# Two transformer blocks on one core: the second root of a norm moved behind the projections, and four places reordered

### Which function is being tuned?

```python
def rmsnorm(x, gain):
    x32 = x.astype(jnp.float32)
    y = x32 * lax.rsqrt(jnp.mean(x32 * x32, axis=-1, keepdims=True) + RMS_EPS)
    return (y * gain.astype(jnp.float32)).astype(x.dtype)

def first_block(x, mem, ...):
    h = token_mixer(rmsnorm(x, norm_mix_pre), ...)
    x = x + rmsnorm(h, norm_mix_post)
    h = memory_cross_attention(rmsnorm(x, norm_cross_pre), rmsnorm(mem, mem_norm), ...)
    x = x + rmsnorm(h, norm_cross_post)
    h = conv_glu_ffn(rmsnorm(x, norm_ffn_pre), ...)
    return x + rmsnorm(h, norm_ffn_post)

def conv_glu_ffn(xn, w_up, conv_w, conv_b, w_down):
    gate, up = jnp.split(xn @ w_up, 2, axis=-1)
    gate = causal_dwconv(gate, conv_w) + conv_b
    return (jax.nn.silu(gate) * up) @ w_down

def second_block(x, ...):
    h = x + hybrid_mixer(rmsnorm_2(x, norm_mix), ...)     # forgetting and sparse attention, gated branches
    h = h + peer_ffn(rmsnorm_2(h, norm_ffn), ...)         # 16,384 single-neuron experts, product keys
    return rmsnorm_2(h, norm_final)
```

### What does the change do?

At the norms 2 to 5 (before the cross attention, the feed-forward block, the second mixer and the experts) x is no longer multiplied by its reciprocal root before the transposes. The raw rows are transposed, scaled by the gain and rounded in halves of a tile, and tile 0 is transposed within the last products before. The reciprocal root, which is computed meanwhile, is applied to what the projections give: as a column where tokens lie on the partitions, or as a row (`root_T`, a transposed copy) where they lie along the free axis. The roots of the accumulators (`joint`) are taken from two half squares, and the residual is added in halves. Four places are reordered: the first rounding of the memory weights on ScalarE comes before the head norms; the first cross scores come between the two halves of the second query projection; the transposes of tile 0 of the forgetting outputs move one unit earlier in the attention; the sum of the gated branches and its transposes go by halves. In the feed-forward block VectorE scales gate and up by the row, and ScalarE does the rounding of the hidden values.

```diff
@@ PE: transposes and first projection of a norm
+            def tile_T(k, t):
+                for h in range(2):
+                    b = bank(("xn", k, t, h))
+                    pe.wait_ge(S("x_half"), 4 * (k - 2) + 2 * t + h + 1)
+                    for i in range(4):
+                        c = 4 * h + i
+                        ins = nc.tensor.transpose(b[:, i * P:(i + 1) * P], x[:, t, c * P:(c + 1) * P], ident)
+                    done(ins, ("xn", k, t, h))
+            def proj_unscaled(name, key, k, X=X2):
+                banks = [bank(name)[:, 0:T], bank((*name, 1))[:, 0:T]]
+                pe.wait_ge(S("xnh_ready"), 8 + 2 * (k - 1))
+                for j in range(2):
+                    q, r = piece(key, j)
+                    for c in range(KC):
+                        if j == 0:
+                            pe.wait_ge(S("xh_chunk"), 8 * (k - 2) + c + 1)
+                        wh, wl = part(r, lambda z: z[:, c * P:(c + 1) * P])
+                        ins = mm(banks[j], wh, X[0][:, c, :], start=c == 0, stop=False)
...
+                        mm(banks[j], wl, X[0][:, c, :], start=False, stop=False)
+                for j in range(2):
...
+                        ins = mm(banks[j], wh, X[1][:, c, :], start=False, stop=c == KC - 1)
...
+            def root_row(k):
+                pe.wait_ge(S("root_rows"), k - 2)
...
+                    ins = nc.tensor.transpose(acc[:, 0, 0, t * P:(t + 1) * P], root_rows[:, t, :], ident)
@@ PE: where they are called
-            norm_T(2)
-            proj_fresh(("cq", 0), ("cq", 0), 2)
-            proj_T(("cq", 1), ("cq", 1))
-            pe.wait_ge(S("cq_copied"), 2)
+            tile_T(2, 1)
+            proj_unscaled(("cq", 0), ("cq", 0), 2)
+            def first_scores():
+                pe.wait_ge(S("cq_copied"), 2)
+                score(len(ATT1))
+            proj_T(("cq", 1), ("cq", 1), X2, first_scores)
+            pe.wait_ge(S("cq_copied"), 3)
             attention(ATT2, len(ATT1))
...
-            proj_acc(3, [("down", i) for i in range(FC // 2)], (hidh, hidl), gated)
-            norm_T(4)
+            proj_acc(3, [("down", i) for i in range(FC // 2)], (hidh, hidl), gated, {(1, FC - 1): lambda: tile_T(4, 0)})
+            tile_T(4, 1)
...
+                        if i == len(units) - 2:
+                            tile_to_T(("ysT", 0), ofox, 0)
...
-                     {(1, 3): lambda: merged_T(0)})
-            proj_acc(6, [("wout", i) for i in range(4)], X2, merged, {(0, 2): lambda: merged_T(1)})
+                     {(1, 2): lambda: merged_T(0, 0), (1, 3): lambda: merged_T(0, 1)})
+            proj_acc(6, [("wout", i) for i in range(4)], X2, merged,
+                     {(0, 2): lambda: merged_T(1, 0), (0, 3): lambda: merged_T(1, 1), (1, 7): lambda: tile_T(5, 0)})
@@ ACT
             def acc_root(use, t):
-                act.wait_ge(S("acc_ready"), NT * (use - 1) + t + 1)
-                root_of(accf[:, t, :], t, rms, "acc_squared")
+                for n in range(2):
+                    act.wait_ge(S("acc_ready"), 4 * (use - 1) + 2 * t + n + 1)
+                    i = 2 * t + n
+                    link(A(squared[:, 0:512], acc[:, t, n, :], ACT.Square, accum_out=sbank[:, i:i + 1]), "acc_squared")
+                act.wait_ge(S("half_mean"), NT * (use - 1) + t + 1)
+                link(A(rms[:, t:t + 1], sbank[:, 2 * t + 1:2 * t + 2], ACT.Sqrt, scale=1.0 / DM, bias=half_mean[:, t:t + 1]),
+                     "rms")
             def joint_roots(use, key):
-                root_ready()
                 acc_root(use, 0)
                 feed(key)
-                x_root(use, 0)
                 acc_root(use, 1)
-                x_root(use, 1)
+            def tile_XH(k, g, X):
+                for t in range(NT):
+                    for h in range(2):
+                        b = got(act, ("xn", k, t, h))
+                        for i in range(4):
+                            c = 4 * h + i
+                            ins = A(X[:, c, t * P:(t + 1) * P], b[:, i * P:(i + 1) * P], ACT.Copy, scale=C(g, c))
...
+            feed(MEM[0])
             for k in range(2):
                 act.wait_ge(S("hn_ms"), k + 1)
@@ DVE
             def joint(use, key):
...
-                    link(tt(tmp, accf[:, t, :], gain, ALU.mult), "acc_free")
+                    link(tt(tmp[:, 0:512], acc[:, t, 0, :], gain[:, 0:512], ALU.mult))
+                    link(ts(half_mean[:, t:t + 1], sbank[:, 2 * t:2 * t + 1], 1.0 / DM, EPS, ALU.mult, ALU.add), "half_mean")
...
+                    link(tt(tmp[:, 512:DM], acc[:, t, 1, :], gain[:, 512:DM], ALU.mult), "acc_free")
                     inverse(t, rms)
-                    link(stt(out=x[:, t, :], in0=tmp, scalar=rstd[:, t:t + 1], in1=x[:, t, :], op0=ALU.mult, op1=ALU.add),
-                         "resid" if t else "resid_first")
-                    if t == 0:
-                        feed(key)
-                    normed_tile(x, rms_x, t)
+                    for h in range(2):
+                        half = slice(h * 512, (h + 1) * 512)
+                        link(stt(out=x[:, t, half], in0=tmp[:, half], scalar=rstd[:, t:t + 1], in1=x[:, t, half],
+                                 op0=ALU.mult, op1=ALU.add), "x_half")
+                    remainder(2 * SLOT_AT[key] + 2 + t, (2 * SLOT_AT[key] + 2 + t) % NR)
@@ DVE, feed-forward block
-                    dve.wait_ge(S("ff_gate"), f + 1)
-                    o, p = fa[:, f % 2, :], gpad[:, f % 2, :]
+                if f <= FC:
+                    g = f - 1
+                    o, p = fa[:, g % 2, :], gpad[:, g % 2, :]
+                    link(tt(p[:, 2:258], got(dve, ("up", g))[:, 0:T], root_T, ALU.mult), "dve_step" if g else "ffn_gate")
...
-                    link(tt(ht, fa[:, (f - 1) % 2, :], b[:, T:2 * T], ALU.mult))
-                    link(V.tensor_copy(hidh[:, f - 1, :], ht))
-                    link(tt(hidl[:, f - 1, :], ht, hidh[:, f - 1, :].bitcast(F32), ALU.subtract), "ffn_hidden")
+                    link(tt(ht[:, g % 2, :], fa[:, g % 2, :], b[:, T:2 * T] if g else b[:, 0:T], ALU.mult), "ffn_up")
+                    link(tt(ht[:, g % 2, :], ht[:, g % 2, :], root_T, ALU.mult), "ff_prod")
+                if f >= 3:
+                    g = f - 3
+                    dve.wait_ge(S("ff_hid"), g + 1)
+                    link(tt(hidl[:, g, :], ht[:, g % 2, :], hidh[:, g, :].bitcast(F32), ALU.subtract), "ffn_hidden")
```

More of the change, by code:

```diff
@@ L168, in attention @@
                 job(("score", u0 + i), "att_scaled")
+            if units is ATT3 and i == len(ATT3) - 2:
+                job(("ysT", 0), "ysT_ready")
             if units is ATT3 and i == 0:
@@ L184, in attention, with norm @@
             if units is ATT3 and i == len(ATT3) - 1:
-                job(("ysT", 0), "ysT_ready")
                 job(("ysT", 1), "ysT_ready")
-    def norm(k):
-        for c in range(4):
-            job(("xn", k, c), "xT_ready")
+    def norm(k, t=None):
+        for c in range(4) if t is None else range(2):
+            job(("xn", k, c) if t is None else ("xn", k, t, c), "xT_ready")
     norm(0)
@@ L227, in jobs @@
     job(("yT", 1), "yT_ready")
-    norm(2)
-    for i in range(2):
-        job(("cq", i), "cq_copied")
+    norm(2, 0)
+    norm(2, 1)
+    job(("cq", 0), "cq_copied")
+    job(("cq", 0, 1), "cq_copied")
+    job(("cq", 1), "cq_copied")
     attention(ATT2, len(ATT1))
     job(("coT", 1), "coT_ready")
[L233 to L236, removed]
+    norm(3, 0)
+    norm(3, 1)
+    job(("up", 0), "ffn_gate")
+    job(("up", 0, 1), "ffn_up")
+    job(("up", 1), "ffn_up")
+    for f in range(2, FC):
+        job(("up", f), "ffn_up")
+    norm(4, 0)
+    norm(4, 1)
     for i in range(7):
@@ L257, in jobs @@
         job(("mT", i), "mT_ready")
-    norm(5)
+    norm(5, 0)
+    norm(5, 1)
     for i in range(8):
         job(("pq", i), "pq_copied")
+        if i == 0:
+            job(("pq", 0, 1), "pq_copied")
     for t in range(NT):
@@ L392, in build @@
         hidh, hidl = (z.rearrange("p (k t) -> p k t", k=FC) for z in split("hid", pl, FC * T))
-        ht = pl.take(T)
+        ht = pl.take(2 * T).rearrange("p (k t) -> p k t", k=2)
         gpad = pl.take(2 * 258).rearrange("p (k t) -> p k t", k=2)
@@ L431, in build @@
         cand = pick.rearrange("p h k j -> p h (k j)")
+        UH, UL = (z.rearrange("p (c t) -> p c t", c=KC) for z in split("un", pl, KC * T))
+        xs = pl.take(KC * T).rearrange("p (c t) -> p c t", c=KC)
         rT = columns[:, 0:3 * T].rearrange("p (k t) -> p k t", k=3)
@@ L590, in proj_fresh, with proj_T @@
                 done(ins, name)
-            def proj_T(name, key):
+            def proj_T(name, key, X=X2, between=None):
                 b = bank(name).rearrange("p (k t) -> p k t", k=2)
                 for k in range(2):
+                    if k and between:
+                        between()
                     q, r = piece(key, k)
                     for c in range(KC):
```

(216 more changed lines are left out.)

153 lines of the change are left out of this document (89 added, 64 removed).

### What did one profiled run look like?

The page is one execution under the profiler, slowest core; times in us unless marked ns, Lnnn a source line. Parts: engine busy times, 40 slices in busy tenths (PEclk is TensorE's granted clock), DMA queues, the critical chain, the costliest instruction groups (busy, mean ns, idle before and its releaser), DMA issues.

```text
span 1566.0 us, 30024 instructions
## 1 busy us (share of the span) xinstructions
PE 1491.3 (95%) x10194; PEld 1378.2 (88%) x10194; DVE 1146.3 (73%) x2152; ACT 838.1 (54%) x1174; POOL 19.0 (1%) x25
## 2 busy tenths in 40 slices
PE   7998977999989999998999999999999999999998
PEld 6887966999869999878999999999988888889997
DVE  5767655788655566665499999999888888876665
ACT  7634555544456466654577666777633433334443
POOL 0000000000003000000000000000000000000000
PEclk9999988999999999999999999999999999999999
DMA  6452441555644532254476776444477777766553
GB/s 271 137 172 76 151 145 55 186 181 181 207 135 155 178 126 82 81 189 164 157 223 219 216 222 203 136 139 144 154 251 244 238 243 240 240 206 203 187 185 139
DMA packets 97494, 276.41 MB, mean 177 GB/s; under 512 B 10760, under 2 KB 37256, under 8 KB 96908
## 3 DMA queue, kind: packets, MB, share of 16 engines
q1 hardware_dynamic: 65664, 240.54, 47.2%
q10 hardware_dynamic: 31756, 34.88, 6.3%
HBM read 260.16 MB, written 16.26 MB: 177 GB/s over the span
## 4 chain that ended last, share of the span: by engine, by line
PE 81%; DVE 9%; ACT 5%; issue 2%; DMA 1%; PEld 0%; ACTq 0%; DVEq 0%; PEldq 0%
PE acc L1150 7%; PE acc L1154 7%; PE acc L1153 7%; PE ring L545 7%; PE ring L548 6%; PE ring L549 6%; PE acc L1072 5%; PE acc L1076 5%; PE acc L1077 5%; PE ring L1114 4%; PE acc L545 3%; PE acc L548 3%; PE acc L549 3%; DVE sb_halves L1728 3%; PE ring L1137 2%
## 5 line engine op out<-in xcount | busy, mean ns | idle before, releaser
L1728 DVE TENSOR_TENSOR sb_halves<-sb_raw,sb_halves 128x1024 fp32r<-128x1024 f32 x450 | 546.4, 1229 | 193.0 <-ACT sb_halves L1218 189.6
L1218 ACT ACTIVATE sb_halves<-sb_raw 128x1024 fp32r<-128x1024 f32 x450 | 469.7, 1058 | 316.0 <-PE acc L1150 167.3
L1072 PE MATMUL acc<-sb_XH,sb_halves 128*128 128x256 f32 x800 | 232.8, 291 | 4.6 <-ACT sb_early L1542 4.4
L545 PE MATMUL ring<-sb_XH,sb_halves 128*128 128x256 f32 x784 | 224.7, 287 | 3.1 <-DVE sb_halves L1728 3.1
L1077 PE MATMUL acc<-sb_XH,sb_halves 128*128 128x256 f32 x800 | 226.1, 283 | 0.0
L1076 PE MATMUL acc<-sb_XL,sb_halves 128*128 128x256 f32 x800 | 226.1, 283 | 0.0
L548 PE MATMUL ring<-sb_XL,sb_halves 128*128 128x256 f32 x784 | 223.5, 285 | 0.0
L549 PE MATMUL ring<-sb_XH,sb_halves 128*128 128x256 f32 x784 | 223.3, 285 | 0.0
L1150 PE MATMUL acc<-sb_halves,sb_coefh 128*128 128x512 f32 x512 | 200.3, 391 | 2.0 <-DVE sb_coefl L2278 2.0
L1153 PE MATMUL acc<-sb_halves,sb_coefh 128*128 128x512 f32 x512 | 200.0, 391 | 0.0
L1154 PE MATMUL acc<-sb_halves,sb_coefl 128*128 128x512 f32 x512 | 199.9, 390 | 0.0
(11 more groups left out here) (335 smaller groups left out, 2532.6 us busy)
## 6 DMA issues: line engine op xcount, KB each, us to landing
sb_raw<-wstream SPq DMA_DIRECT2D x450, 512.0 KB, 3.6
ahead<-sb_early ACTq DMA_DIRECT2D x100, 128.0 KB, 2.5
sb_area<-ahead ACTq DMA_DIRECT2D x98, 128.0 KB, 3.4
sb_area<-gains ACTq DMA_DIRECT2D x4, 512.0 KB, 4.4
sb_area<-consts SPq DMA_DIRECT2D x1, 1782.0 KB, 13.4
sb_area<-mem ACTq DMA_DIRECT2D x1, 1024.0 KB, 11.4
relvec<-relrow ACTq DMA_DIRECT2D x1, 1024.0 KB
sb_area<-keys ACTq DMA_DIRECT2D x1, 1024.0 KB, 5.5
```

What stands on the lines that cost most here:

```text
L545: ins = mm(out, w[0], x[0], start=first, stop=False)
L1072: ins = mm(o, w[0], XH[:, c, :], start=c == 0, stop=False)
L1218: A(hi[:, r, :], raw[:, r, :], ACT.Copy).then_inc(S("hi_ready"), 1)
L1728: tt(lo[:, r, :], raw[:, r, :], hi[:, r, :].bitcast(F32), ALU.subtract).then_inc(S("lo_ready"), 1)
```

### How long did it take before?

| | |
|---|---|
| median of 3 runs | 1563.71 us (1563.61 to 1568.01) |
| the profiled execution, own time and span | 1567.91 us, 1566.0 us |
| TensorE busy | 1491.3 us, 95% |
| VectorE busy | 1146.3 us, 73% |
| ScalarE busy | 838.1 us, 54% |
| chain that ended last | TensorE 81%, VectorE 9%, ScalarE 5% |
| mean granted TensorE clock | 0.979 |

### What was predicted before the run?

TensorE, busy for 95% of the span, sets the time. Gains of 20.5 us at the norms and 2.5, 2, 1 and 2 from reorderings sum to 28 us; less 1 us for VectorE, 1537 us is predicted, between 1525 and 1552.

### Faster or slower?

Change in run time: +0.81%.

The changed kernel takes 1577.46 us (median of 6 runs, 1574.55 to 1582.02), the kernel before 1563.82 us beside it: a ratio of 1.0081, 95% interval 1.0066 to 1.0097. It is slower by 0.8%, where 1537 us and faster had been forecast.

What follows compares the result with a forecast made beforehand.

Steps and rivals of the forecast that it cites:

- It just fits: Feed-forward tiles: VectorE's extra multiply (about 0.41 us) and dearer cast (+0.13 us) fit its 0.67 us idle; 1 us taken off.
- the norms: Four changed norms: new chain needs about 4 us, giving back about 5.5 us at each of three, 4 at the last: 20.5.
- the transposes of tile 0: At the changed norms: the first tile's transposes hide in the products before; counted within the norms' 20.5 us, no own size.
- the four places: Reorderings: cross scores give perhaps 2.5 us, forgetting outputs 2, gated sum 1, memory rounding 2.
- the slow clock: TensorE's slow clock after the holes: a little of it may go too; no size given.
- The way to the other side: Feed-forward block: VectorE does not fit, 22 tiles take 1.4 us more each, about 31 us, ending at 1567 us.

### Why was the prediction wrong?

A gain of 27 us had been forecast, and the kernel became 0.8% slower. The main cause is a loop in program order in the feed-forward block. The change gave ScalarE the rounding of the hidden values and put it ahead of the rounding of the next weight pieces. That rounding needs the products that VectorE makes at the end of a tile, and VectorE's next tile begins with the remainders of those same pieces. So the two engines worked in turn: a tile took 6.80 us instead of TensorE's 5.76, about 20 times, which makes up the 20.16 us that the tiles of the block lost in the trace. With only this one instruction moved one tile later, and all of VectorE's work kept, the tile took 5.89 us and the kernel 0.9949 of the kernel before (0.9925 to 0.9973) instead of 1.0081.

- **Failed: "It just fits".** The prediction weighed one more multiply and a dearer cast (0.54 us) against 0.67 us of idle time on VectorE, and took off 1 us for the whole block. The amounts were right: VectorE's part of a tile grew from 5.76 - 0.67 = 5.09 to 6.80 - 1.25 = 5.55 us, and in the slow tile it still idled 1.25 us. What was not looked at was who must wait for whom: even the 0.67 us were a wait for ScalarE, and an idle time measured in the old order says nothing on a new dependence between two engines. The Trainium skill, "PSUM — Partial Sum Buffer", section "Engine vs sequencer instructions", has the queues of ScalarE and VectorE as strict first in, first out; the trace agrees: ScalarE stood idle for 0.55 us at the rounding of the hidden values, whose input was not there, and began the weight pieces behind it only 0.03 us after its end, while with that rounding moved it began them 0.03 us after the silu.
- **Missing: the end of the tile pipeline.** The prediction had no term for it. The change made the pipeline one tile deeper and put the table load for the root (1.28 us) ahead of the down projection's pieces, so TensorE stood for 7.24 us instead of 0.21. With the first pieces rounded between the last tiles no wait there was over 1.04 us and the kernel took 1.0024 of the time before (1.0009 to 1.0040). With this move and that of the hidden values' rounding together it took 0.9914 (0.9893 to 0.9936).
- **Half right: the norms.** The forecast was 5.5 us at each of three norms and 4 at the last, from an estimate of 4 us for the new chain. At the norm behind the feed-forward block the first part held: the second tile's transposes came 2.80 us behind the last product instead of 7.01. Then 4.20 us passed to the first product instead of 2.66, and the hole shrank only from 9.67 to 7.00 us; at the last norm from 8.08 to 4.46 by the two traces, at all four together by 11.8 us where 20.5 had been forecast. The mis-sized term was the step from the transposes to the first product. The new projection takes two of the ring's four banks, which the activation remainders of tile 0 free, and VectorE makes a weight remainder (1.23 us) first; in a run with both moves and that remainder behind them the hole was 5.87 us.
- **Mis-sized too: the transposes of tile 0.** They moved out of the hole, but TensorE still spends 1.04 us on them within the products before. So at that norm about 2.67 - 1.04 = 1.6 us was net, and at the four together some 8 of the 20.5 us. This is the largest part of what still lacks with both moves, where the kernel gained about 14 us and not the 27 of the forecast.
- **Right in kind: the four places.** The wait for the memory weights' remainders (2.9 us) is gone. The wait behind the cross scores, which is TensorE's wait for their exponentials from ScalarE, fell from 4.2 to 2.5 us. The wait for the forgetting outputs (2.9 us) and the one for the gated sum (1.6 us) are gone, but the waits for weight remainders in that stretch rose from 0.9 to 2.9 us.
- **Hardly moved: the slow clock.** The prediction hoped that a little of it would go. Behind the shorter hole ahead of the cross query the products still run 0.21 us apart from 208.28 to 213.86 us, at a granted clock of 0.50 (1.2 GHz), then 0.12 us apart at 1.00 (2.4 GHz); before, the slow stretch behind that hole was as long (214.09 to 219.70). Over the four norms it fell from 17.7 to 16.4 us, and the new hole ahead of the down projection added one of 3.1 us.

The way to the other side that the prediction named, VectorE not fitting, with 1.4 us more per tile, had the right place and nearly the right size, 1.04 us; but its mechanism was another, no row gave its size, and the two outcomes on that side, within 0.3% and slower, got a chance of 0.03 each. The loop stands in the order of the two programs; tracing it once around a tile would have shown it before any run.

### What carries over to other kernels?

When work moves from one engine to another, write down each engine's program for one period and follow the waits around: a loop of two engines costs the sum of the steps along it (here 5.09 + 0.10 + 0.45 + 1.16 = 6.80 us) although both show idle time. Put an instruction that waits for the end of a period behind the feeding of the next one, and feed the next stage while a deepened pipeline drains. When a chain is shortened, ask what its last step waits for next; here it was buffers, freed by an engine with other work first.

### What did the runs show of the hardware?

The table load took 1.28 us, and the next instruction of ScalarE started at 416.27, 0.01 us behind its end. The Trainium skill, "ScalarE: Activation LUTs", section "What ACT_TABLE_LOAD costs", gives about 1283 ns for the load and as much again and more (1380 ns) for a drain; the first agrees; the second does not show here, neither ahead of this load, which started 0.01 us behind the instruction before it, nor behind it.
